# Split of the raw residual, inverse root at eviction, tanh gates and no drains in a six-layer kernel

**Profiler page.** One profiled execution on the slowest core, in us unless ns is written; L12 is line 12 of the kernel. 1 busy time (PEld: TensorE's weight loads), 2 busy tenths in 40 slices (PEclk: granted clock), 3 DMA queues, 4 the chain that ended last, 5 costly groups with the idle time before them and its releaser, 6 DMA issues.

```text
span 2028.0 us, 31200 instructions
## 1 busy us (share of the span) xinstructions
PE 1817.7 (90%) x12756; PEld 1662.2 (82%) x12756; DVE 1147.9 (57%) x1951; ACT 1004.9 (50%) x2107; POOL 232.2 (11%) x215
## 2 busy tenths in 40 slices
PE   5988989999898897898989998999878999899987
PEld 4866879888887895787789998898767999888976
DVE  3743683556557763456443656666554366565754
ACT  3653453466448333446432237776353133678534
POOL 1111121011100110011110201120001110012000
PEclk8985999999898897799987989999987689899988
DMA  5410677656333221153153533333336254333431
GB/s 143 124 63 21 109 118 135 106 101 109 107 127 122 84 63 62 59 110 103 62 116 104 120 88 123 105 105 125 121 108 141 66 119 125 105 104 105 137 119 63
DMA packets 253928, 209.29 MB, mean 103 GB/s; under 512 B 68590, under 2 KB 246465, under 8 KB 253658
## 3 DMA queue, kind: packets, MB, share of 16 engines
q1 hardware_dynamic: 245514, 203.07, 38.4%
q10 hardware_dynamic: 8272, 4.23, 1.2%
HBM read 206.23 MB, written 1.05 MB: 102 GB/s over the span
## 4 chain that ended last, share of the span: by engine, by line
PE 71%; DVE 11%; ACT 9%; issue 5%; DMA 2%; POOL 1%; SPq 1%; ACTq 0%; DVEq 0%; POOLq 0%
PE psum L805 69%; ACT weights_hi L1202 3%; DVE weights_lo L1622 2%; PE psum L914 1%; DMA weights<-in_b_w_in 1%; DVE split_tmp L1881 1%; POOL squares L2393 1%; ACT squares L1378 1%; DMA weights<-in_w_in 1%; ACT sigmoid_tmp L1218 1%; ACT sigmoid_tmp L1216 1%; ACT arena L1378 1%; ACT normed_hi L1347 1%; DVE arena L1765 0%; DVE arena L1686 0%
## 5 line engine op out<-in xcount | busy, mean ns | idle before, releaser
L805 PE MATMUL psum<-normed_hi,weights_hi 128*128 128x256 f32 (+1 forms) x2672 | 829.2, 310 | 122.8 <-DVE weights_lo L1622 39.5
L805 PE MATMUL psum<-normed_hi,weights_lo 128*128 128x256 f32 (+1 forms) x2672 | 792.2, 296 | 0.0
L805 PE MATMUL psum<-normed_lo,weights_hi 128*128 128x256 f32 (+1 forms) x2672 | 791.7, 296 | 0.0
L805 PEld LDWEIGHTS psum<-normed_hi,weights_hi 128*128 128x128 f32 x2672 | 537.8, 201 | 155.9 <-issue 72.8
L1622 DVE TENSOR_TENSOR weights_lo<-weights,weights_hi 128x2048 fp32r<-128x2048 f32 (+4 forms) x195 | 434.9, 2230 | 195.5 <-ACT weights_hi L1202 195.3
L805 PEld LDWEIGHTS psum<-normed_lo,weights_hi 128*128 128x128 f32 x2672 | 540.2, 202 | 2.6
L805 PEld LDWEIGHTS psum<-normed_hi,weights_lo 128*128 128x128 f32 x2672 | 538.6, 202 | 0.0
L1202 ACT CAST weights_hi<-weights 128x2048 fp32r<-128x2048 f32 (+4 forms) x195 | 357.0, 1831 | 114.7 <-PE psum L805 86.6
L805 PE MATMUL psum<-arena 128*64 128x128 f32 (+14 forms) x2096 | 335.8, 326 | 26.8 <-issue 10.7
L805 PEld LDWEIGHTS psum<-arena 64*128 64x128 f32 (+8 forms) x2096 | 247.9, 189 | 100.1 <-issue 58.1
L1216 ACT ACTIVATE sigmoid_tmp<-psum 128x256 f32<-128x256 f32 (+2 forms) x156 | 59.3, 380 | 222.0 <-PE psum L805 221.6
(11 more groups left out here) (231 smaller groups left out, 1845.2 us busy)
## 6 DMA issues: line engine op xcount, KB each, us to landing
weights<-in_w_in SPq DMA_DIRECT2D x60, 1024.0 KB, 5.3
weights<-in_b_w_in SPq DMA_DIRECT2D x32, 1024.0 KB, 9.4
weights<-in_c_w_in SPq DMA_DIRECT2D x16, 1024.0 KB, 5.4
weights<-in_a_w_in SPq DMA_DIRECT2D x12, 1024.0 KB, 5.1
weights<-in_w_up SPq DMA_DIRECT2D x12, 1024.0 KB, 5.0
weights<-in_a_w_in SPq DMA_DIRECT2D x32, 256.0 KB, 4.6
weights<-in_a_w_out SPq DMA_DIRECT2D x8, 1024.0 KB, 5.1
weights<-in_b_w_out SPq DMA_DIRECT2D x8, 1024.0 KB, 5.1
```

The costliest lines, as they stand in the source:

```text
L805: return do.matmul(out, lhsT, rhs, start=start, stop=stop, skip_group_check=True)
```

**Old kernel.**

| | before |
|---|---|
| median of 3 runs | 2028.74 us (2019.96 to 2030.78) |
| profiled execution | 2029.83 us |
| its span, first to last instruction | 2028.0 us |
| mean granted clock of PE | 0.900 |
| busy: PE, DVE, ACT, POOL | 1817.7, 1147.9, 1004.9, 232.2 us |
| matmuls, DVE, ACT, POOL instructions | 12756, 1951, 2107, 215 |

**Task.**

```python
def rmsnorm(x, g):
    xf = x.astype(jnp.float32)
    y = xf * lax.rsqrt(jnp.mean(xf * xf, axis=-1, keepdims=True) + EPS)
    return (y * g.astype(jnp.float32)).astype(x.dtype)

# first block, layer i
u = rmsnorm(h, norm_gain[i])
y = branch(u)          # projections u @ w_in, a mixer, gates, then (o * silu(z)) @ w_out
h = h + jnp.where(valid[None, :, None], y, 0.0)

def attention_branch(u, w_in, q_gain, k_gain, sinks, w_out, valid, pos):
    q, k, v, z = _split(u @ w_in, (A_W, A_KVW, A_KVW, A_W))
    q = rope(rmsnorm(q.reshape(bsz, lp, A_HEADS, A_HD), q_gain), pos)
    k = rope(rmsnorm(k.reshape(bsz, lp, A_KV, A_HD), k_gain), pos)
    o = sliding_window_attention(q, k, v, sinks, valid)
    return (o * jax.nn.silu(z.astype(jnp.float32))).astype(u.dtype) @ w_out

# second block, layer i
h = rmsnorm_2(x, norm_g[i])
z = h @ w_in[i]        # q, k, v of three attentions, their gates, three merge gates
branches = jnp.stack([o_a * silu(a_g), o_b * silu(b_g), o_c * silu(c_g)], axis=2)
up = jnp.einsum('bsnw,nwd->bsnd', branches, w_up[i])
gates = jax.nn.sigmoid(merge.reshape(B, S, N_BRANCH, D))
x = x + jnp.sum(gates * up, axis=2) @ w_out[i]
x = x + (p[i] @ w_ple[i]) * jax.nn.sigmoid(rmsnorm_2(x, ple_norm_g[i]) @ w_ple_gate[i])
```

**Patch.**

1. The norms. A group of kind `start`, `residual` or `ple` now carries the next norm's gain. ACT squares the chunk and at lag 0 also writes `u_hi` as chunk times gain, rounded; DVE writes `u_lo` at lag 1. Nothing waits for the inverse root there: it is made after the last norm sum and multiplied in when DVE evicts a group's result (`evict`, or `evict_rows` with the root turned into a column by PE for groups that lie tokens by channels; the rope groups of S take it into cosine and sine). `norm` is gone from all engines, and POOL's part with it.
2. Split sources. Mixer outputs, branches and `y` have hi and lo halves of their own in dead parts of the arena (`parts`), so that no split waits until the old halves are used. In A and B the split follows the units or heads that are done, in C it goes by chunk, and `y` by group.
3. Gates. sigmoid(x) is 0.5 (1 + tanh(x/2)): DVE evicts at lag 0, ACT does one Tanh at lag 1, DVE (t + 1) times x at lag 2; factors 0.5 are folded into later scales. The conv's first tap goes to ACT and its silu by Tanh too.
4. Table sets. Stretches with Tanh use another set than those with Ln; explicit loads stand at the borders. ACT_TABLE_LOAD: 3 before, 49 after.
5. Order. No drain between layers, before B's output, or round the ple stage; LAGS is longer by one; A's lead is k, q0 to 3, v, q4 to 7, z0, and seven z groups instead of six lie between the units; q4 to 7 take their head and rotation banks from `proj`. The chunks of x at the start are groups too, behind the vectors' transposes; 18 transfers of vector rows go from SP's queue to ACT's.

```diff
-LAGS = (4, 3, 2, 1)
+LAGS = (5, 4, 3, 2, 1)
...
# ACT, stage(g, lag)
+                if g.kind in ("silu", "sigmoid") and lag == 1:
+                    x = gate_tmp.of(g.key)[:, 0:g.n] if g.kind == "silu" else g.dst
+                    act.wait_ge(copied_dve, g.key)
+                    do.activation(g.dst, x, ACT.Tanh, scale=0.5).then_inc(*gate_power.mark(g.key))
...
-                if g.kind in ("residual", "ple") and lag == 0 and g.arg:
-                    act.wait_ge(added, g.key)
-                    do.activation(sq[:, g.m, g.t0:g.t0 + g.n], xT[:, g.m, g.t0:g.t0 + g.n], ACT.Square) \
-                        .then_inc(*squared.mark(g.key))
+                if g.kind in ("residual", "ple", "start") and g.arg:
+                    x = xT[:, g.m, g.t0:g.t0 + g.n]
+                    if lag == 0:
+                        act.wait_ge(added, g.key)
+                        do.activation(sq[:, g.m, g.t0:g.t0 + g.n], x, ACT.Square).then_inc(*squared.mark(g.key))
+                        if g.gain is not None:
+                            do.activation(u_hi[:, g.m, g.t0:g.t0 + g.n], x, ACT.Copy, scale=g.gain[:, g.m:g.m + 1]) \
+                                .then_inc(*normed_hi.mark(g.arg, g.m))
+                    if lag == 1 and g.m == DC - 1:
+                        act.wait_ge(norm_summed, g.arg, DC - 1)
+                        inverse_root(rstd[:, 0:g.n], work.of(g.arg)[:, 0:g.n], D, g.arg)
...
             def attention_layer(lay):
-                norm(lay.norm, 0, N1)
-                for x, g in enumerate(lay.k + lay.v + lay.q + lay.z[:2]):
-                    turn(g, [("table", x)] if lay is A0 else ())
-                turn.drain()
+                for g in lay.lead:
+                    if g is lay.z[0]:
+                        do.preload_act_table_set("exp_and_others")
+                    turn(g, lay.within.get(g.key, ()))
                 attention(lay)
-                split_hi(("o", lay.name), lay.o[:, :, lay.first:N1], lay.first, N1 - lay.first, 0, range(DC))
+                do.preload_act_table_set("natural_log_exp_and_others")
                 for g in lay.out:
                     turn(g)
-                turn.drain()
...
# DVE
+            def evict(g, dst):
+                dve.wait_ge(projected, g.key)
+                dve.wait_ge(rooted, g.src)
+                do.tensor_tensor(dst, proj.of(g.key)[g.rows, 0:g.n], rstd[g.rows, 0:g.n], ALU.mult) \
+                    .then_inc(*copied_dve.mark(g.key))
+                proj.empty((g.key,), copied_dve, g.key)
...
+                if g.kind == "silu":
+                    if lag == 0:
+                        evict(g, gate_tmp.take(dve, g.key)[:, 0:g.n])
+                    if lag == 2:
+                        dve.wait_ge(gate_power, g.key)
+                        do.scalar_tensor_tensor(g.dst, g.dst, 1.0, gate_tmp.of(g.key)[:, 0:g.n], ALU.add, ALU.mult) \
+                            .then_inc(*gated.mark(g.key))
...
+                if g.kind in ("residual", "ple", "start") and g.arg:
+                    if lag == 1 and g.gain is not None:
+                        at = slice(g.t0, g.t0 + g.n)
+                        dve.wait_ge(normed_hi, g.arg, g.m)
+                        do.scalar_tensor_tensor(u_lo[:, g.m, at], xT[:, g.m, at], g.gain[:, g.m:g.m + 1],
+                                                u_hi[:, g.m, at].bitcast(F32), ALU.mult, ALU.subtract) \
+                            .then_inc(*normed_lo.mark(g.arg, g.m))
```

More of the change, by code:

```diff
@@ L529, in plan_hgrn @@
             lay.z_groups = [Group(name, "z", m, "silu", s, lay.z[:, m, :], n=N1) for m in range(8)]
-            lay.out = out_groups(lay, "out", ("o", name), 0, N1, then)
+            parts[("o", name)] = [o_hi[:, c, :] for c in range(DC)], [o_lo[:, c, :] for c in range(DC)]
+            lay.out = out_groups(lay, "out", ("o", name), 0, N1, then, gain)
             column_panels(W, 1024, lay.f_groups)
@@ L736, in build, with spare_banks @@
             p.before = halved[x - NHIGH] if x >= NHIGH else None
+        def spare_banks(g):
+            return proj if g.name == "q" and g.m >= 4 and g.kind == "norm_rope" else work
         def view(ap, p):
@@ L869, in step @@
             def step(what, *of):
+                if what == "table" and of[0] == 1:
+                    bank = work.take(pe, "sinks")
+                    pe.wait_ge(small_in, "positions")
+                    mm(bank[:, 0:32], C("ones")[0:1, :], kept_row[0:1, 0:32]).then_inc(*spread.mark("sinks"))
                 if what == "table" and of[0] in (3, 5):
@@ L1181, in tensor_program @@
             second_layer(S1)
+            turn.drain()
             for t in range(2):
@@ L1225, in inverse_root @@
                 do.activation(dst, dst, ACT.Exp, scale=-0.5).then_inc(*rooted.mark(*what))
-            def small(tmp, g):
-                return tmp[0:P, 0:g.cols.stop - g.cols.start] if g.turned else tmp[:, 0:g.n]
             def stage(g, lag):
-                bank = proj.of(g.key)
-                if lag == 0 and g.kind not in ("residual", "ple", "up", "bias", "index_weight"):
+                out = proj.of(g.key)[g.rows, 0:g.n]
+                if g.kind == "copy" and lag == 0 and g.on == "act":
@@ L1333, in scalar_program, with split_hi @@
             turn = Turns(begin, stage, step)
-            def norm(name, t0, n, split=True):
-                act.wait_ge(norm_summed, name, DC - 1)
-                inverse_root(rstd[:, 0:n], work.of(name)[:, 0:n], D, name)
-                work.empty((name,), root_log, name)
-                for c in range(DC if split else 0):
-                    act.wait_ge(normed, name, c)
-                    do.copy(u_hi[:, c, t0:t0 + n], split_tmp.of(name, c)[:, 0:n]).then_inc(*normed_hi.mark(name, c))
-            def split_hi(name, src, t0, n, first, chunks):
+            def split_hi(name, src, chunks, scale, t0=0):
                 for c in chunks:
-                    do.copy(u_hi[:, first + c, t0:t0 + n], src[:, c, :]).then_inc(*normed_hi.mark(name, c))
+                    do.activation(parts[name][0][c][:, t0:], src[c][:, t0:], ACT.Copy, scale=scale) \
+                        .then_inc(*normed_hi.mark(name, c))
             def attention(lay):
@@ L1605, in scalar_program @@
             second_layer(S1)
-            norm(("norm", "final"), X0, SEQ, split=False)
+            turn.drain()
             for x in (0, 2):
@@ L1750, in stage @@
                     proj.empty((g.key,), added, g.key)
+                if g.kind == "start" and lag == 0:
+                    dve.wait_ge(projected, g.key)
+                    do.tensor_copy(xT[:, g.m, :], out).then_inc(*added.mark(g.key))
+                    proj.empty((g.key,), added, g.key)
                 if g.kind == "ple" and lag == 0:
```

687 lines of the change are left out of this document (355 added, 332 removed).

**Estimate beforehand.** PE (TensorE) was taken to set the end, with gains from its idle time and low clock. Terms 35 + 8 + 8 + 37 + 4 + 6 = 98 off 2029.8 gave 1931.8, as median 1931 us, range 1875 to 1990.

**After the run.** New time over old: 0.9524, so faster.

The changed kernel takes 1929.7 us (median of four runs, 1926.35 to 1932.59), the kernel before 2026.72 (four runs): a ratio of 0.9524, interval 0.9492 to 0.9556. Forecast were 1931 us in a range of 1875 to 1990. The profiled execution has a span of 1927.2 us at a mean granted clock of 0.926.

A forecast was written before the change was run, and what follows sets the result against it.

The forecast's parts named there:

- Norms, 35: Between layers: six norm waits go (21.1 us) and clock behind them returns (14); 35 us saved, bounds 15 and 40.
- Ple stage, 8: Ple stage to S1: no drain, a serial chain of 2.5 us per ple group; 8 us saved, 3 to 12.
- B's passage, 8: B heads to output: drain and block of splits go, the split follows each head; 8 us saved, 5 to 9.
- Ups, 4: Up-projections: pipelined y split replaces four waits of 8.3 us by a shorter chain; 4 us saved, 0 to 8.
- Start, 6: Start and first lead: residual chunks in series from 11.1 us, 3 us saved there and 3 in the lead; -3 to 10.
- Bank waits, 37: Gates: DVE evicts at once, so bank waits fall from 27.1 to 2 us, clock gives 12; 37 saved, 10 to 45.
- Costed at nothing: B's linear stage, B's heads with their table loads, C's pairs and crossing, second-block jobs: taken as 0 us.
- Rival 1: At the gates, the bank wait moves to DVE's eviction and the clock stays low: 1978 us, chance 0.21.
- Rival 2: Fewer pauses also keep PE's clock up inside the attention stages, 50 us more gained: 1882 us, chance 0.15.
- Rival 3: All 46 new table loads stand on the path ahead of exponentials, costing 59 us: 1991 us, chance 0.04.
- Rival 4: Output stages and last ups: weight cuts come late and PE waits at 28 panels, 118 us: 2050 us, chance 0.03.
- Rival 5: No change: serial chains and table loads eat exactly what the pauses gave; chance 0.03.

The follow-up runs named there:

- first late-place experiment: Changed kernel with ACT's and DVE's cut of the first ple-gate panel moved ahead of the last output group in S0 and S1: 1927.73 us, 0.9516.

**Why the prediction was right.**

The time was right, and so was the direction of the mechanism, waits of PE that go and clock that comes back. Term by term it is less good. (PE's idle time before is 210.3 us, 2028.0 less 1817.7, where I wrote about 205; no term of the sum uses it.)

*Norms, 35.* The waits went at the four boundaries of the first block, with clocks of 1.00 behind them. The idle time in the windows of the earlier trace rows and of after went from 13.4 us (2.70, 2.73, 3.28 and 4.67) to 0.76, and their work at the low clock, (1 - clock) x 2 x length less that idle time, was about 10 us (23.7 less 13.4), half of which comes back: 12.6 + 5, some 18, where four of the six shares of the forecast make 23. At the two passages to the ple gates nothing was gained: 4.69 us idle at 0.72 before, 4.65 at 0.72 after. The step that failed is "six waits go": I took the norm as the only thing late there and didn't ask what was next late, the cut of the gate panel, which begins only behind the last output group. The first late-place experiment shows it. The seven waits of the norm's row could have told me: those behind A0, B and C are 2.7 us each, the two at these passages 4.36, A1's 4.39 and the one into S1 6.77. In the trace before, the longer ones have a weight cut or a transfer's issue in their chain.

*Ple stage, 8.* The chain of a group was right in kind. One group in the kernel after, DVE and ACT in turn:

```profile
1438.82 0.41 DVE L1831 SCALAR_TENSOR_TENSOR arena<-arena,psum 128x256 f32<-128x256 f32 x1
...
1439.72 0.42 ACT L1350 ACTIVATE squares<-residual 128x256 f32<-128x256 f32 x1 [1.34 <-DVE residual L1835]
1440.05 0.49 ACT L1352 ACTIVATE normed_hi<-residual,vectors 128x256 fp32r<-128x256 f32 x1
...
1440.57 0.48 DVE L1840 SCALAR_TENSOR_TENSOR normed_lo<-residual,vectors,normed_hi 128x256 fp32r<-128x256 f32 x1 [0.88 <-ACT normed_hi L1352]
...
1440.97 0.42 DVE L1831 SCALAR_TENSOR_TENSOR arena<-arena,psum 128x256 f32<-128x256 f32 x1
```

From one L1831 to the next it is 2.15 us for my 2.5. But the passage into S1 then waits 5.92 us for the root, behind a transfer that ACT issues, a cut and two loads; from the last output sum to the last ple sum 2.4 us were saved in S0, where I had 8, and 5.4 in S1, where I had none. I had costed the two loads of the last root at nothing beside the drain (the last wait of the final norm grew from 4.4 to 6.2 us), but had not looked at ACT's own queue of transfers, where the issue stood before already.

*B's passage, 8.* 4.3 us of idle time gone and the clock at 1.00: 6 to 7 us. *Ups, 4:* nothing; L1765's 8.3 is 10.7 under L1851. The chain of add, hi and lo takes the place of the wait it replaced. *Start, 6:* the start itself gave nothing. The first weight cut begins at 30.51 us instead of 30.14, because `opened` puts it behind the chunks, and these begin late: I took 11.1 us for the first, but it comes at 16.89, since PE's first matmul waits 15.2 us for a transfer (in_cmp_pe_v) where it waited 10.2 for another. That the cut is late was in the order; I had read its cause as the norm alone.

*Bank waits, 37.* The row fell as forecast, from 27.1 to 1.7, but I had half of the reason and the wrong price. The release at the eviction was not needed: a bank held until the Tanh costs nothing (A apart, where it was not tried), and the gates alone take 16.0 us out of the row by the shorter chain. And the row is not the gain: with the bank free at once but four steps on ACT, 49 us are lost in other rows. I had priced only the row of waits that names the gating step. ACT's three steps for each gate stand also ahead of the weight cuts and of other steps, whose waits have other rows. The term is about 51 instead of 37.

*What the sum did not have.* The gates alone end at a span of 1975.3; 48.1 us remain for everything else, where the forecast had 61. Of these, A0 up to its output has 13.1, B 11.7, S0 10.7 and A1 7.0. For A0 and A1 the forecast held 6 and the boundary's share. In A0 PE is idle 6.3 us between its first projection and 147 us, against 13.7 in the matching stretch before. Whether the order of the lead, the additional `proj` banks of q4 to 7 or the split sources brought this was not taken apart; it stays open.

*Costed at nothing.* B's heads and B's linear stage: right (160.00 of 160.00 us busy; B up to its output gained 10.7 us, which the boundary and the passage explain). The table loads: partly wrong. An additional load costs 0.73 us; if the first 46 cost as much as the 32 that were added, an estimate, that is 34 us; 35 of the 46 are in the kernel with the gates alone as well, so its 51 us are what is left after them.

*Rivals.* Rival 1: no, 0.2 us at the evictions. Rival 2: in part, the mean clock went to 0.926, just below the 0.93 I named, and 42 us came that way for the 30 forecast. Rival 3: in part, by the 0.73. Rival 4: no; in the output projections PE waits for no weight cut, and 2.9 us in all for squares. Rival 5: no.

So the total was right because errors cancelled, which is luck: too much for norms, ups and start, too little for the gates and for A0 and A1.

**What to carry to other kernels.**

When a wait is removed, look for what would have been late in the same place anyway, since the removed wait has hidden it: here a cut begun too late and an inverse root behind a DMA issue. A row of waits names what came last, and a wait longer than its like in the same row is worth a look at what else stands in its chain. Price a shorter chain on an engine by all that stands behind it in that engine's queue, not by the one row of waits that names it. Putting the length back (idle steps) and making the one change alone in the kernel before are a cheap pair of runs; compare them by stage, as like totals can come from different places. Small edits whose effects lie inside the interval one by one can be tried together, with the trace to say that each did what it should.

**What the runs showed of the hardware.**

- About 40% of this gain came as clock: 42.3 us less busy time for nearly the same matmuls beside 58.5 us less waiting. In the other direction it was the same: of the 47.5 us by which the span with idle steps is longer, 18.4 are busy time.
- The length of a pause does not settle the clock. At A0's end one of 2.67 us went with 0.66 over 10 us, and with the drains two of 0.54 and 1.04 us went with 1.00. But in C, PE waits 2.68 us at one stroke for the same step in the changed kernel and in the one with drains, and is busy 7.32 of the 10 us in both; the clock was 0.83 in the one and 1.00 in the other. No run shows what tells them apart, so a clock seen behind one pause of one profile is weak evidence of what the pause costs. The two windows:

```profile
693.80:703.80 10.00, 7.32 (x50) 7.28 (x50) 8.25 (x14) 2.47 (x3) 2.40 (x1) 0.83 0.34 107
699.80:709.80 10.00, 7.32 (x64) 7.29 (x64) 8.44 (x16) 2.48 (x3) 2.43 (x1) 1.00 0.34 107
```

- A load of an activation table took 1.28 us with the next one 0.01 us behind it, no drain, and still cost the end time 0.73 us on an engine that is busy less than half of the span.
- The issue of one rearranged transfer kept ACT's queue 4.63 us (4.67 before), and PE waited for what stood behind it. It is not a fixed price: the same kind of transfer took 1.61 us to issue at A1's end, and its twin just ahead of it 0.60 to 0.66.
